# Pacing expert gathers: an earlier first tile of sums, and a last choice with sums alone

**Profile.** One profiled execution on the slowest core, in us unless ns is written; L12 is line 12 of the kernel. 1 busy time (PEld: TensorE's weight loads), 2 busy tenths in 40 slices (PEclk: granted clock), 3 DMA queues, 4 the chain that ended last, 5 costly groups with the idle time before them and its releaser, 6 DMA issues.

```text
span 4027.9 us, 36772 instructions
## 1 busy us (share of the span) xinstructions
PE 2568.6 (64%) x11992; PEld 1569.3 (39%) x11992; DVE 2339.9 (58%) x5605; ACT 527.3 (13%) x1143; POOL 2279.8 (57%) x2086
## 2 busy tenths in 40 slices
PE   6768785356797876666786876657695433333354
PEld 5557574243464543433554643423463210000011
DVE  4231499865537887665457886655436885444410
ACT  2211130111101311211102301211100000000000
POOL 1000145437655776667665766757663757777775
PEclk9858897667798888877898988867797765555578
DMA  4203488659998999899999999999996979999998
GB/s 142 93 12 137 168 300 292 226 163 347 357 405 341 399 405 398 312 351 369 382 413 344 396 408 362 334 331 359 352 414 243 377 268 382 406 371 386 409 410 352
DMA packets 371021, 1300.60 MB, mean 323 GB/s; under 512 B 39824, under 2 KB 69520, under 8 KB 365712
## 3 DMA queue, kind: packets, MB, share of 16 engines
q0 software_dynamic: 294912, 1073.87, 70.1%
q1 hardware_dynamic: 70160, 211.80, 14.2%
q10 hardware_dynamic: 5760, 12.59, 0.8%
HBM read 1285.12 MB, written 12.98 MB: 322 GB/s over the span
## 4 chain that ended last, share of the span: by engine, by line
PE 30%; DVE 23%; POOL 18%; DMA 12%; issue 9%; DVEq 5%; ACT 3%; POOLq 0%; ACTq 0%; SPq 0%
DMA ring<-in_ev,idxT 11%; PE bank L1240 11%; DVE ring L915 10%; POOL ring L606 9%; POOL ring L594 8%; PE bank L1229 6%; PE bank L1250 4%; PE bank L1426 3%; PE bank L1461 2%; DVE nm L1101 1%; DVE arena L868 1%; DVEq L865 1%; DVEq L867 1%; PE bank L1411 1%; DVE arena L1095 1%
## 5 line engine op out<-in xcount | busy, mean ns | idle before, releaser
L594 POOL DMA_INDIRECT ring<-in_eu,eidx x1024 | 1150.5, 1124 | 1262.7 <-DVE eidx L1196 472.9
L915 DVE CUSTOM_DVE_ANT_0 ring<-ring,h_cur 128x1024 f32<-128x1024 f32 x1024 | 1211.5, 1222 | 301.9 <-DMA ring<-in_eu,eidx 300.8
L606 POOL DMA_INDIRECT ring<-in_ev,idxT x1024 | 1117.7, 1091 | 458.0 <-issue 291.0
L1229 PE MATMUL bank<-ring,wide 128*32 128x512 f32 x4096 | 745.4, 864 | 759.0 <-DMA ring<-in_ev,idxT 746.2
L1240 PE MATMUL bank<-arena,wslot 128*128 128x256 f32 (+1 forms) x3248 | 748.9, 389 | 50.8 <-ACT arena L707 37.9
L1240 PEld LDWEIGHTS bank<-arena,wslot 128*128 128x128 f32 (+1 forms) x3248 | 623.4, 194 | 211.4 <-issue 106.6
L1229 PEld LDWEIGHTS bank<-ring,wide 128*32 128x32 f32 x4096 | 147.8, 138 | 1197.4 <-issue 1175.9
L1250 PE MATMUL bank<-arena 128*128 128x128 f32 x1408 | 239.1, 334 | 66.7 <-ACT arena L748 33.0
L1250 PEld LDWEIGHTS bank<-arena 128*128 128x128 f32 x1408 | 218.1, 241 | 98.0 <-ACT arena L748 43.4
L1426 PE MATMUL bank<-arena 128*128 128x64 f32 x528 | 113.4, 395 | 169.6 <-ACT arena L780 169.6
L1117 DVE TENSOR_TENSOR arena<-arena,bank 128x256 f32<-128x256 f32 x64 | 24.2, 419 | 282.2 <-PE bank L1240 282.2
(11 more groups left out here) (226 smaller groups left out, 2439.6 us busy)
## 6 DMA issues: line engine op xcount, KB each, us to landing
wslot<-in_w_mix SPq DMA_DIRECT2D x32, 1536.0 KB, 9.7
wslot<-in_w_pq SPq DMA_DIRECT2D x64, 576.0 KB, 7.2
wslot<-in_w_qkv SPq DMA_DIRECT2D x48, 512.0 KB, 6.7
wslot<-in_w_fqk SPq DMA_DIRECT2D x32, 512.0 KB, 6.9
wslot<-in_w_out SPq DMA_DIRECT2D x8, 2048.0 KB, 10.4
ring<-in_eu,eidx POOLq DMA_INDIRECT x1024, 6.8
ring<-in_ev,idxT POOLq DMA_INDIRECT x1024, 7.9
wslot<-in_w_z SPq DMA_DIRECT2D x16, 512.0 KB, 7.0
```

The source lines that it names most:

```text
L594: pool.indirect_dma_start(out=ring[:, UPOS[k] % NR, :], out_offset=None, in_=eu, in_offset=bass.IndirectOffsetOnAxis(ap=eidx[:, n % (2 * T ...
L606: pool.indirect_dma_start(out=ring[:, VPOS[k] % NR, :], out_offset=None, in_=ev, in_offset=bass.IndirectOffsetOnAxis(ap=idxT[:, n % (2 * T ...
L915: dve.tensor_tensor_reduce(out=row, in0=row, in1=h_cur[:, n % 3, :], scale=1.0, scalar=0.0, op0=ALU.mult, op1=ALU.add, accum_out=dots[:, n ...
L1229: last = pe.matmul(BY[k][32 * j:32 * j + 32, :], wide32[:, at:at + 32], ring[:, VPOS[4 * q + j] % NR, k * 512:(k + 1) * 512], start=(m == ...
```

**Starting point.**

| | us |
|---|---|
| time, median of 3 runs | 4028.12 (4019.8 to 4053.37) |
| the profiled execution's own time | 4029.6 |
| its span | 4027.9 |
| TensorE busy (matmul) | 2568.6 |
| VectorE busy | 2339.9 |
| GpSimd busy | 2279.8 |
| gathers of `eu`, GpSimd's time to issue 1,024 | 1150.5 |
| gathers of `ev`, GpSimd's time to issue 1,024 | 1117.7 |
| VectorE's dots, 1,024 | 1211.5 |

**Computes.**

```python
proj = h @ w_in
y_a  = _gdn_branch(...)      # conv + SiLU, chunked gated delta rule, gated RMSNorm, @ w_out_gdn
y_b  = _fox_branch(...)      # forgetting attention, 128-query blocks, @ w_out_fox
mix  = sigmoid(gate_a) * y_a + sigmoid(gate_b) * y_b
h = _layernorm(DEEPNORM_ALPHA * h + mix @ w_o)
# _peer(h, wq, keys, u_tab, v_tab):
q = (hf @ wq).reshape(t, 8, 2, 128)
scores = einsum('thpd,hpnd->thpn', q, keys)
...                          # top 16 of each half, top 16 of the 256 pairs: expert, gate
u   = jnp.take(u_tab, e_blk, axis=0)                       # 128 rows of 4 KB for each token
act = gelu(einsum('td,tkd->tk', h_blk, u)) * g_blk
vv  = jnp.take(v_tab, e_blk, axis=0)                       # 128 more
y   = einsum('tk,tkd->td', act, vv)
h = _layernorm(DEEPNORM_ALPHA * h + y)
```

**Change tried.** Three things change in `pace()`, and nothing else in the kernel. First, the dots that are missing after block 0's choice to make 128 + `LAG` = 136 are placed in the first units of block 1's delta rule, 7 in a unit. Second, the rest of the dots of the first six tiles is spread over the units up to the start of the last choice, so that 768 dots are done there; before, 832 were spread up to the end of the last choice. Third, the last choice (33 units) has no dots, and the tokens go evenly from where they stand to 768, in up to 8 a unit.

```diff
     first = UNITS.index(("idx", 0, 0))
     last = UNITS.index(("idx", NB - 1, 0))
-    total = sum(share(kind, b) for kind, b, i in UNITS[first + 1:last + 1])
+    alone = UNITS.index(("top", NB - 1, 0))
+    total = sum(share(kind, b) for kind, b, i in UNITS[first + 1:alone])
...
         else:
-            run += share(kind, b)
-            want = base + round((T * (NB - 1) + 64 - base) * run / total)
+
+            run += share(kind, b) if n < alone else 0.0
+            soon = min(P + LAG - base, 7 * (n - first))
+            want = base + soon + round((T * (NB - 1) - base - soon) * run / total)
         dots.append(max(dots[-1], min(want, ready, dots[-1] + 8)))
...
         ready = dots[s] - P - LAG if dots[s] < P * NT else toks[-1] + 4
+        step = 4
+        if alone < s <= last + 1:
+
+            begin = toks[alone]
+            ready, step = begin + round((T * (NB - 1) - begin) * (s - alone) / (last + 1 - alone)), 8
         if toks[-1] % P == 0 and dots[s - 1] < edge:
             ready = toks[-1]
-        toks.append(max(toks[-1], min(ready // 4 * 4, edge, toks[-1] + 4)))
+        toks.append(max(toks[-1], min(ready // 4 * 4, edge, toks[-1] + step)))
```

**Estimate beforehand.** The prediction took gathers to bound the kernel almost everywhere behind the first choice, with gains where the DMA engines idle. Its sum was 4028 - 47 (last choice) - 10 (tail) - 12 (start) = 3959 us, range 3920 to 4018.

**After the run.** The edit hardly moved the run time (+0.42%).

The changed kernel took 4042.55 us (median of 42 runs, 4023.75 to 4057.77) against 4023.45 us for the kernel before (42 runs): a ratio of 1.0042, 95% interval 1.0032 to 1.0052. It is slower by about 19 us. The profiled execution has a span of 4050.1 us; the one of before has 4027.9.

The account below looks back on a forecast made before the run.

Parts of the forecast that it names:

- The last choice: Last choice, 262 us, VectorE the limit: without 64 dots (73 us) the DMA sets about 198, taken as 215; 47 us less.
- The start: Block 1's half-idle stretch, 800 to 900 us: about 30 gathers (39 us of DMA time) move in; 12 us counted as gain.
- Bound by its gathers almost everywhere: Behind the first choice: gathers limit the kernel almost everywhere, 1.29 us each in the tail; DMA share 0.97 from 1000 to 1200 us.
- The tail: Tail after the last choice: 256 dots and 256 tokens instead of 192 and 328, so 8 gathers less, 10 us.
- The other side: Last choice: TensorE's in-order row landings not overlapped, 98 us more, kernel 4105 us; slower by over 1% given 0.06.

**Why the prediction was wrong.**

**The main cause.** The changed kernel is 19 us slower because its early dots build a lead of gathers that costs time to build and then is worth nothing. The pace reaches the 256 dots that block 0's choice allows 15 units before block 1's choice writes new indices, and GpSimd stands still for 80.8 us there (36.3 us in block 2) while the DMA engines fall to 0.42. By the end of block 1's choice the kernel is 80 us behind, and at the last choice's first queries, where both kernels have 768 dots and 632 tokens done, still 76. The early dots alone made a kernel of 4114.4 us, 91 more than before. The last choice's part hides most of this: alone it took 3978.6 us, 44 less than before. From that kernel, the early start costs 64 us as it stands in the change, and 17 where the lead is given back ahead of the choice, so that nothing runs dry (3995.4 us); of the 47 us between these two, 14 are in the delta rule, where the second has 13 gathers fewer.

The six kernels come in the order of the time for which GpSimd stood waiting for indices that weren't there yet (behind the very first gather, in the profiled executions). Where these times are alike, the kernels still differ by 17 and by 30 us, so that standing is not the only cost:

| what was changed | GpSimd stood, us | time, us |
|---|---|---|
| the last choice's part alone | 0 | 3978.6 |
| both parts, the lead given back ahead of block 1's choice | 0 | 3995.4 |
| nothing (the kernel before) | 54.9 | 4023.5 |
| both parts (the change) | 80.8 + 36.3 | 4042.6 |
| both parts, the lead built in block 1's attention | 80.8 + 37.5 | 4072.3 |
| the early dots alone | 81.9 + 50.7 + 67.9 | 4114.4 |

**The last choice: right, and sized too small.** The prediction said that VectorE limits it, that 64 dots take 73 us of it, and that 262 us would become 198 by the DMA engines, of which it made 215 for waits at TensorE. Measured were 192 us from the first queries to the last indices, against 261 before, and the limit moved as it said: VectorE has 77% of the chain there before and 9% after, and the DMA engines go from 0.80 to 0.99. The 17 us put on top for waits were not there: GpSimd did wait 24.2 us for TensorE to free buffers, but the DMA engines stayed full, at 1.01 between the two index writes. Still, choice and tail together gave 44 us (the part alone) where the prediction had 57. It also didn't see that the kernel before stands still for 54.9 us ahead of the last choice's first index, with the DMA engines at 0.40. That is a pace that meets a cap, in the trace that it had.

**The start: the step that failed.** The prediction moved about 30 gathers into a stretch with the DMA engines half idle. Of their 39 us it counted 12 as won and left the rest to VectorE's time and to waits later, without working out either. Measured beside the other part, the early start costs 64 us. Two things in it were wrong.

- It took a part of the lead as kept. The cap (a count that the pace can't pass until new indices are written) stood in the code (`min(want, ready, ...)`, with `ready` at 256 until the second head of the next choice), and the old pace met that cap one unit ahead of time. Every lead over that pace has to end as a wait at the cap. The prediction didn't follow the pace to the caps. Its number was low too: 101 dots are done after block 0's choice, so that 35 are brought forward, and by the end of the delta rule 33 dots and 36 tokens more are done, not about 30 gathers.
- It took idle DMA engines as room for more gathers. The delta rule is a chain of short steps between VectorE, TensorE and ScalarE, and the engines' order puts the experts' work in between. Its first levels now stand behind eight dots of 1.14 us each, where there were one or two. TensorE waits 38.9 us, in order, for rows of `ev` from 800 to 1000 us, where the kernel before has no such wait. In the kernel before no issue or landing of a gather is on the chain through the delta rule; in the changed one the issue of gathers is 26% of it and the landing of rows 7%. With 62 gathers more (120 against 58 to the last write of `state`) the delta rule took 52 us more.

The timeline of VectorE in the changed kernel, one level of the delta rule and the start of the next, shows such a step; the kernel before had two dots in the place of these eight (columns: start us, us, engine, line, operation, and in brackets the idle time before it and what ended it):

```profile
803.95 0.69 DVE L1047 TENSOR_TENSOR arena<-arena,bank 128x512 f32<-128x512 f32 x1 [5.46 <-PE bank L1258]
804.55 0.68 DVE L1048 TENSOR_TENSOR arena<-arena,bank 128x512 f32<-128x512 f32 x1
805.15 0.69 DVE L1050 TENSOR_TENSOR arena<-arena,levmask 128x512 f32<-128x512 f32 x1
805.75 1.22 DVE L923 CUSTOM_DVE_ANT_0 ring<-ring,h_cur 128x1024 f32<-128x1024 f32 x1
...
813.77 1.23 DVE L923 CUSTOM_DVE_ANT_0 ring<-ring,h_cur 128x1024 f32<-128x1024 f32 x1
814.91 0.09 DVE L923 DVE_READ_ACCUMULATOR2_ANT dots<- 128x1 f32 x1
815.09 0.69 DVE L1047 TENSOR_TENSOR arena<-arena,bank 128x512 f32<-128x512 f32 x1
```

**"Bound by its gathers almost everywhere": only half true.** The prediction read a DMA share of 0.97 as a limit, so that a gather moved out of a stage would shorten it by 1.29 us. Block 1's attention has a floor of its own: with 102 gathers it took 165 us, with 79 it took 164, and with 157 it took 240. The chain says the same. In the kernel before it holds no issue or landing of a gather there, at a DMA share of 0.96, and about half of it is TensorE; with 157 gathers their issue is 53% of it and the landing of rows 13%. So a full stage becomes longer when gathers are added and need not become shorter when they are taken away. Part of the floor may be the granted clock, which fell from 0.69 to 0.65 with the 79 gathers; that wasn't separated. This goes with the 17 us that the early start cost even where the lead was given back without a dry stretch: 38 us of delta rule were paid, the attention returned none of them, and the merge 17 (173.5 us against 190.8, in single executions). Block 3 of the changed kernel was 18.8 us shorter up to its choice, but single executions of kernels with the old list there differ by 13 us, so that this shows little.

**The tail: not settled.** The prediction had 10 us less, for eight gathers; the profiled execution has 14.7 us more. The eight gathers aren't there: GpSimd runs ahead, so that in both kernels it issued 515 gathers behind the last index. The four profiled kernels that have the new order of the tail took 697.1 to 726.1 us there, the two with the old one 686.2 and 704.8, and the issue of one gather of `eu` took from 1.003 to 1.116 us on the mean. The ranges overlap; no run took the order alone.

**The other side.** The way to a slower kernel that the prediction named, TensorE held up by the tokens in the last choice, at 4105 us, didn't occur. The kernel was slower by a way that it hadn't listed.

**What to carry to other kernels.**

A fixed pace has caps, points where the work depends on what isn't made yet. Lay the old and the new pace side by side at every cap before counting anything, since a lead that meets a cap is lost as idle time. An idle transfer engine is room only if the engines that must take up the data have room too: ask what stands behind the added work in their order. And a stage at 0.96 of one engine can have a second limit right below: look whether that engine is on the stage's chain at all, and take work away as well as adding it.

**What the runs showed of the hardware.**

The gathers' rate is high and not constant: in the tails, whole windows of 100 us hold 404 to 410 GB/s at a DMA share of 1.02 or 1.03, others with the same kind of work 358 to 377 at 0.96 to 1.00. In the dots that begin the tail, the changed kernel (first window) and the one that gave the lead back ahead of block 1's choice (second) differ so, over 100 us of the same order of work:

```profile
3430.60:3530.60 100.00, 0.31 (x1) 0.18 (x1) 86.40 (x142) 0.31 (x1) 78.44 (x71) 0.50 0.99 367
```
```profile
3386.50:3486.50 100.00, 0.48 (x1) 0.18 (x1) 95.62 (x157) 0.71 (x2) 76.83 (x77) 0.50 1.02 404
```

71 gathers against 77, with GpSimd busy with the issue, or in the 0.3 us between two, in nearly all of either window. What makes the issue longer at times wasn't tried. The Trainium skill ("DMA: Bandwidth & Descriptors", Specifications) gives about 358 GB/s as the limit of a core's HBM. The traces here don't agree: in the tail of the kernel that gave the lead back, from 3500 to 3900 us, it is passed with 409 and 410 GB/s. The same page's section Bandwidth has 425 GB/s for a large load on a single core, which is nearer.
